# 22 modulation tiles summed earlier on VectorE, with three slots in the even input projection

**Profile.** How to read it: one execution, slowest core, us unless ns; L and a number is a source line. 1 busy time by engine, 2 the same in 40 slices (tenths; PEclk the granted TensorE clock), 3 DMA queues, 4 the chain that set the end, 5 groups by cost and what they waited for, 6 DMA issues and landing times. The chain is left out here.

```text
span 2861.5 us, 34715 instructions
## 1 busy us (share of the span) xinstructions
PE 2615.2 (91%) x12926; PEld 1702.5 (59%) x12926; DVE 1592.2 (56%) x3138; ACT 650.0 (23%) x1415; POOL 157.6 (6%) x179
## 2 busy tenths in 40 slices
PE   6999899999999999889688799999899898799998
PEld 4888788998478888667544333333488544233332
DVE  4887577776678777676536133334544723233334
ACT  4132365655211110011231100000212512000000
POOL 0000223221000000000100000000000000000000
PEclk8999899999999999999888999999999999999999
DMA  8322211110754236424147999999522048999998
GB/s 319 119 81 74 90 45 30 34 42 7 273 184 149 88 117 214 148 91 140 44 177 299 412 419 419 419 419 419 212 91 74 1 195 353 419 419 419 419 420 349
DMA packets 114131, 618.48 MB, mean 216 GB/s; under 512 B 13137, under 2 KB 13729, under 8 KB 64161
## 3 DMA queue, kind: packets, MB, share of 16 engines
q1 hardware_dynamic: 103680, 581.39, 51.8%
q0 software_dynamic: 8832, 30.44, 3.2%
q10 hardware_dynamic: 1440, 4.29, 0.4%
HBM read 606.51 MB, written 9.56 MB: 215 GB/s over the span
## 5 line engine op out<-in xcount | busy, mean ns | idle before, releaser
L3261 PE MATMUL bank<-arena 128*32 128x512 f32 (+2 forms) x2048 | 407.6, 613 | 40.0 <-DMA arena<-in_w 28.9
L524 PE MATMUL bank<-arena 128*128 128x256 f32 x1776 | 414.7, 387 | 29.8 <-ACT arena L492 13.4
L524 PEld LDWEIGHTS bank<-arena 128*128 128x128 f32 x1776 | 340.1, 193 | 102.3 <-issue 34.4
L3261 PEld LDWEIGHTS bank<-arena 128*32 128x32 f32 (+2 forms) x2048 | 134.9, 132 | 287.4 <-issue 276.5
L3289 PE MATMUL bank<-arena 128*32 128x512 f32 (+2 forms) x1024 | 210.3, 636 | 35.0 <-DMA arena<-in_w 32.7
L3303 PE MATMUL bank<-arena 128*128 128x512 f32 x448 | 219.7, 614 | 5.5 <-DVE arena L3424 1.8
L264 PE MATMUL bank<-arena 128*128 128x512 f32 (+1 forms) x608 | 213.0, 505 | 0.9 <-PEq L2700 0.9
L3438 DVE SCALAR_TENSOR_TENSOR arena<-bank,arena 128x512 f32<-128x512 f32 x224 | 168.3, 751 | 75.9 <-PE bank L3303 63.9
L337 DVE SCALAR_TENSOR_TENSOR arena<-arena 128x1024 f32<-128x1024 f32 x128 | 155.2, 1243 | 39.5 <-DMA arena<-in_mods 39.2
L264 PEld LDWEIGHTS bank<-arena 128*128 128x128 f32 x608 | 115.0, 190 | 96.1 <-issue 89.0
L3289 PEld LDWEIGHTS bank<-arena 128*32 128x32 f32 (+2 forms) x1024 | 69.3, 136 | 171.7 <-issue 167.0
(11 more groups left out here) (500 smaller groups left out, 3902.2 us busy)
## 6 DMA issues: line engine op xcount, KB each, us to landing
arena<-in_w SPq DMA_DIRECT2D x384, 1024.0 KB, 20.0
arena<-in_dense SPq DMA_DIRECT2D x180, 512.0 KB, 4.4
arena<-in_mods SPq DMA_DIRECT2D x128, 512.0 KB, 4.6
arena<-core_rows POOLq DMA_DIRECT2D x48, 256.0 KB, 3.9
arena<-in_xT SPq DMA_DIRECT2D x2, 2048.0 KB, 11.0
token_rows<-arena ACTq DMA_DIRECT2D x8, 512.0 KB, 5.9
arena<-c_row_silu SPq DMA_DIRECT2D x5, 512.0 KB, 4.4
gdn_gate<-arena POOLq DMA_DIRECT2D x8, 256.0 KB, 2.7
```

Of the source, the lines that this page charges most:

```text
L524: mm = pe.matmul(out, w[:, k, :], x[:, k, :], start=(k == 0), stop=(k == K1 - 1))
L3261: mm = pe.matmul(self.bank[2 + t][part, :], xT[i % 2][:, 2 * q + k, part], w[j][:, k, t, :], start=(q == 0 and k == 0), stop=(q == 3 and k ...
```

**Starting point.**

| what | value |
|---|---|
| time, median of 3 runs | 2868.09 us (2865.86 to 2870.88) |
| the profiled execution's own time | 2863.36 us |
| its span | 2861.5 us, granted PE clock 0.964 of full speed |
| busy: PE, DVE, ACT | 2615.2, 1592.2, 650.0 us |
| feed-forward, input product (830 to 1060 us): PE, DVE busy | 230.0, 181.4 of 230 us |
| feed-forward, output product (1060 to 1180 us): PE, DVE busy | 120.0, 88.3 of 120 us |
| even input projection (1225 to 1365 us): PE, DVE busy | 127.1, 96.3 of 140 us |
| even output projection and the start of the experts (1480 to 1580 us): PE, DVE busy | 84.9, 54.7 of 100 us |
| experts of the even layer, 1573 to 2003 us (page, slices 23 to 28) | 412 to 419 GB/s moved by the DMA engines |

**Reference program.**

```python
mod_l = jnp.split(s_lat @ w_mod[i] + b_mod[i], 6, axis=-1)      # first block
x_lat = x_lat + mod_l[2] * y_lat
x_lat = x_lat + mod_l[5] * conv_glu(modulate(...), ffn_w_in, ffn_conv_w, ffn_conv_b, ffn_w_out)
...
cond = jax.nn.silu(c)
for layer in range(DEPTH_2):                                      # even layer, odd layer
    mod = (cond @ ada_w[layer] + ada_b[layer])[:, None, :]
    shift1, scale1, gate1, shift2, scale2, gate2 = jnp.split(mod, 6, axis=-1)
    h = _rms(x, norm1_w[layer]) * (1 + scale1) + shift1
    y = _even_mixer(h, ...) if layer % 2 == 0 else _odd_mixer(h, ...)
    x = x + gate1 * y
    h = _rms(x, norm2_w[layer]) * (1 + scale2) + shift2
    x = x + gate2 * _hier_moe(h, ...)
```

**Patch.** The first tiles of the stages move: first mixer's output projection 22 tiles (was 21), feed-forward 75 (was 54), of which 37 beside its input product (was 22) and 38 beside its output product (was 32); even input projection 12 (was 16) with three slots in place of one; even output projection 3 (was 21). In the feed-forward's input product the eight slots become four, in an area that is filled only later. In the even input projection two loads are issued at the start, the third when the first pair of tiles is done, and the others from the seventh weight tile on.

```diff
@@ -58,8 +58,8 @@
 
 
 NMODS = 128
-MOD_SETS = (0, 37, 91)
-MOD_PARTS = {"project": (0, 3), "finish": (16, 7), "ffn_in": (37, 8), "ffn_out": (59, 4), "even_in": (91, 1), "even_out": (107, 3)}
+MOD_SETS = (0, 38, 113)
+MOD_PARTS = {"project": (0, 3), "finish": (16, 7), "ffn_in": (38, 4), "ffn_out": (75, 4), "even_in": (113, 3), "even_out": (125, 3)}
 TILE0, _n = {}, 0
 for _name, _count in DENSE:
     TILE0[_name] = _n
@@ -309,9 +309,11 @@
     def mod_slot(self, n):
 
         part, first, slots, i = self.mod_place(n)
-        at = {"project": 16384, "finish": 25600, "ffn_in": 25600, "ffn_out": KD * L + KF * L + 2048,
-              "even_in": 35520, "even_out": 5120}[part]
-        return self.cols(self.free0 + at + D * i, D)
+        at, step = {"project": (16384, D), "finish": (25600, D), "ffn_in": (25600 + 7 * L // 2, KF // 2 * L // 2),
+                    "ffn_out": (KD * L + KF * L + 2048, D), "even_in": (11264, D), "even_out": (5120, D)}[part]
+        if part == "even_in" and i == 2:
+            return self.cols(self.free0 + 35520, D)
+        return self.cols(self.free0 + at + step * i, D)
 
     def mod_row(self, n):
 
@@ -1422,7 +1424,7 @@
                 sp.dma_start(self.x, self.ins["xT"].rearrange("p (k t) -> p k t", k=KD)).then_inc(x_in, 16)
                 for m in range(KD):
                     self.load_until(sp, w0 + m + 1)
-                    for n in range(23 + 3 * m, min(26 + 3 * m, 37)):
+                    for n in range(23 + 3 * m, min(26 + 3 * m, 38)):
                         self.mod_load(sp, n)
 
             @block.scalar
@@ -1445,10 +1447,10 @@
                 dve.wait_ge(self.mod_row_loaded(16), 64)
 
                 def beside(m):
-                    for n in range(16 + 3 * m, 19 + 3 * m) if m < 7 else []:
+                    for n in range(16 + 3 * m + (m > 0), 20 + 3 * m) if m < 7 else []:
                         self.mod_sum(dve, n)
                     if m == 6:
-                        self.mod_keep(dve, 16, 37).then_inc(kept, 1)
+                        self.mod_keep(dve, 16, 38).then_inc(kept, 1)
                         dve.wait_ge(kept, 1)
                         self.gains(dve, self.S("norm2_g"), self.mod["lat"][:, 32:40])
 
@@ -1583,7 +1585,7 @@
         added, squared, gains, totals, weights, both = (self.sem("final_" + n) for n in
                                                         ["added", "squared", "gains", "totals", "weights", "both"])
         lat, even = self.mod["lat"], self.mod["even"]
-        mods_kept, quiet = self.sem("ffn_mods_kept"), [t for t in range(21) if t not in (5, 9, 10, 15, 16)]
+        mods_kept, turns = self.sem("ffn_mods_kept"), [1 if t in (5, 10, 15, 16) else 2 for t in range(21)] + [0]
         job = (h, self.x, L, self.norm_r[0], self.mod["g1"], lat[:, 24:32])
         g2, r1, r12, inv, tmp = self.mod["tmp"][:, 0:KD], self.norm_r[0], self.norm_r[1], self.norm_sq[0], self.norm_sq[1]
         left, right = slice(0, N2), slice(N2, L)
@@ -1605,22 +1607,23 @@
             @block.sync
             def _(sp):
                 self.clear_past(sp)
-                self.mod_row_load(sp, 37)
-                for n in range(37, 45):
+                self.mod_row_load(sp, 38)
+                for n in range(38, 42):
+                    if n == 41:
+                        sp.wait_ge(scaled, KD)
                     self.mod_load(sp, n)
                 for m in range(KF):
                     self.load_until(sp, w0 + 2 * m + 2)
-                    for n in (45 + 2 * m, 46 + 2 * m):
-                        if n < 59:
+                    for n in (42 + 2 * m, 43 + 2 * m):
+                        if n < 75:
                             self.mod_load(sp, n)
                 sp.wait_ge(made, KF)
-                for n in range(59, 63):
+                for n in range(75, 79):
                     self.mod_load(sp, n)
                 for t in range(KF):
                     self.load_until(sp, w1 + t + 1)
-                    for n in (63 + 2 * quiet.index(t), 64 + 2 * quiet.index(t)) if t in quiet else []:
-                        if n < 91:
-                            self.mod_load(sp, n)
+                    for n in range(79 + sum(turns[:t]), min(79 + sum(turns[:t + 1]), 113)):
+                        self.mod_load(sp, n)
 
             @block.tensor
             def _(pe):
@@ -1734,7 +1737,7 @@
                     act.wait_ge(added, k + 1)
                     act.activation(h[:, k, :], self.x[:, k, :], ACT.Square).then_inc(squared, 1)
                 act.wait_ge(totals, 1)
-                self.mods_until(act, 91)
+                self.mods_until(act, 113)
                 self.act.after(act, act.activation(r1, self.bank[0][:, :], ACT.Ln, scale=1.0 / D, bias=self.C("eps")))
                 act.activation(inv, r1, ACT.Exp, scale=-1.0).then_inc(weights, 1)
                 act.wait_ge(weights, 1)
@@ -1809,8 +1812,8 @@
                     dve.tensor_tensor(a[:, m, :], cv[m % 2], a[:, m, :], ALU.mult).then_inc(acts, 1)
                     if m >= J:
                         j = m - J
-                        if j == 0:
-                            self.mods_until(dve, 59)
+                        if j == 7:
+                            self.mods_until(dve, 75)
                         dve.wait_ge(acts, m + 1)
                         input_sums(a[:, j, left], a[:, j, right], a[:, m, left], a[:, m, right],
                                    [at[:, i, j, :] for i in range(4)], 4 + 4 * j)
@@ -1837,9 +1840,9 @@
                     if m >= 1:
                         glu(m - 1)
                     if m == 0:
-                        dve.wait_ge(self.mod_row_loaded(37), 16)
-                    for n in (37 + 2 * m, 38 + 2 * m):
-                        if n < 59:
+                        dve.wait_ge(self.mod_row_loaded(38), 16)
+                    for n in (38 + 2 * m, 39 + 2 * m):
+                        if n < 75:
                             self.mod_sum(dve, n)
                 glu(KF - 1)
                 def sum_squares(k):
@@ -1883,11 +1886,10 @@
                         sum_squares(k)
                     if t + 2 < KF:
                         out_sums(t + 2)
-                    if t in quiet:
-                        for n in (59 + 2 * quiet.index(t), 60 + 2 * quiet.index(t)):
-                            self.mod_sum(dve, n)
+                    for n in range(75 + sum(turns[:t]), 75 + sum(turns[:t + 1])):
+                        self.mod_sum(dve, n)
                     if t == 20:
-                        self.mod_keep(dve, 37, 91).then_inc(mods_kept, 1)
+                        self.mod_keep(dve, 38, 113).then_inc(mods_kept, 1)
                 dve.wait_ge(mods_kept, 1)
                 self.gains(dve, self.S("norm1_2", 0, 8), even[:, 8:16], self.S("final_g"))
                 dve.wait_ge(weights, 1)
@@ -1911,11 +1913,15 @@
                 self.clear_past(sp)
                 for m in range(len(dsts)):
                     self.load_until(sp, w0 + m + 1)
-                    if name == "even" and m < 16:
-                        if m == 0:
-                            self.mod_row_load(sp, 91)
-                            sp.wait_ge(odd, 2)
-                        self.mod_load(sp, 91 + m)
+                    if name == "even" and m == 0:
+                        self.mod_row_load(sp, 113)
+                        self.mod_load(sp, 113)
+                        self.mod_load(sp, 114)
+                    if name == "even" and m == 2:
+                        sp.wait_ge(odd, 2)
+                        self.mod_load(sp, 115)
+                    if name == "even" and 6 <= m < 15:
+                        self.mod_load(sp, 110 + m)
 
             @block.tensor
             def _(pe):
@@ -1952,9 +1958,12 @@
 
                 def mods(m):
                     if m == 2:
-                        dve.wait_ge(self.mod_row_loaded(91), 16)
-                    if m >= 2:
-                        self.mod_sum(dve, 89 + m)
+                        dve.wait_ge(self.mod_row_loaded(113), 16)
+                    if 2 <= m < 13:
+                        self.mod_sum(dve, 111 + m)
+                    if m == 15:
+                        self.mod_sum(dve, 124)
+                        self.mod_keep(dve, 113, 125)
 
                 for i in range(pairs):
                     combine(dve, i, lambda n: side(i, n))
@@ -2019,14 +2028,11 @@
             def _(sp):
                 sp.dma_start(self.router(), self.ins["w_route"][layer].rearrange("p (k m) -> p k m", k=KD)).then_inc(self.router_loaded, 16)
                 if layer == 0:
-                    self.mod_row_load(sp, 107)
-                    for n in range(107, 110):
+                    self.mod_row_load(sp, 125)
+                    for n in range(125, NMODS):
                         self.mod_load(sp, n)
                 self.load_until(sp, w0 + KD, ahead=0)
                 self.early_experts(sp, layer)
-                if layer == 0:
```

(14 more changed lines are left out.)

**Effect.** New time over old: 0.9885, so faster.

The changed kernel takes 2833.2 us (2831.65 to 2837.07, 4 runs) against 2867.8 us (2865.86 to 2870.88, 4 runs): ratio 0.9885, 95% interval 0.9873 to 0.9897, so 34.6 us less, between 29.5 and 36.4 us by the interval.

What follows compares the result with a forecast made beforehand. PE was taken to bound every stage touched, except where made to wait. The terms -11 - 6 + 1 = -16 us gave 2852 us, range 2845 to 2859.

Steps and rivals of the forecast that it cites:

- Even output projection, forecast -11 us: Even output projection: three tiles loaded ahead of the experts end the waits, 8.6, 1.4 and about 0.9 us, so -11 us.
- The experts follow whole: Experts behind the even output projection: they start when it ends, stream at up to 419 GB/s, and shift whole.
- Even input projection, forecast -6 us: Even input projection: three slots uncouple sums and weight loads from waits; -6 us of PE's 9.3 us, twelve sums remaining.
- Feed-forward, forecast +1 us: Feed-forward: 21 more sums of about 1.2 us on DVE, mostly hidden; +1 us allowed.
- fall behind by 0.3 us a round: Feed-forward input product, later rounds: two sums exceed DVE's idle 2.10 us; some 2 us lag over seven rounds, buffered.
- PE waits for DVE nowhere in this stage: Feed-forward: PE was said to wait for DVE nowhere there before the change.
- The one more sum in the first mixer's projection: First mixer's output projection: one extra sum, for which nothing more was allowed.

**Why the prediction was right in direction and too small.**

The forecast was -16 us; the time fell by 34.6 us (2867.8 to 2833.2), and the stages by 31.4 us in the profiled executions. The main cause is the even input projection, which went from 151.8 to 132.7 us, 19.2 us less: with one slot, tiles and weight loads came late, so that DVE was late and PE waited for it, and at its end a sum, a load and another sum ran when PE had nothing left to do. The second is the even output projection, 81.2 to 70.3 us, where a tile stood in the queue behind six expert loads. The forecast had the second right and gave the first a third of its size. Put back one at a time, the one slot, the two sums at the end and 18 of the tiles of the output projection cost 13.9, 7.7 and 12.1 us of kernel time, 33.7 of the 34.6 us together.

*Even output projection, forecast -11 us: right, 10.95 us.* Six expert loads of 1 MB lay ahead of the fourth tile in SP's order, so DVE stood 19 us, the residual additions behind its sum freed PE's banks late, and PE idled 8.6 us and came back slow. With the 21 tiles put back in this stage it takes 81.04 us, and the kernel 2845.3 us; with the same 21 tiles loaded ahead of the expert weights the stage takes 70.27 us. So the order of the loads was the whole cost, and moving the sums away was one way to mend it: with 21 tiles left there in the new order the kernel takes 2835.1 us. The Trainium skill, "DMA: Bandwidth & Descriptors", section "Queues, rings and completion order", says that each DMA engine takes a queue's descriptors in ring order. The traces agree: the tile that was issued behind six expert loads reached DVE 16.5 us after its issue (1477.39 less 1460.93), the one issued ahead of them after 4.5 us (1462.06 less 1457.52).

*The experts follow whole: right.* They took 503.6 us after 504.2 us; nothing was given back.

*Even input projection, forecast -6 us: this is the step that failed. It measured -19.2 us, and the term was too small in three ways.* It was read from two of PE's waits for DVE, 6.0 and 3.3 us, and a third of those was held back because twelve sums remain in DVE's chain.

First, nearly all of it came back: the two waits fell to 0.9 us. Twelve sums were not too much for DVE; what made it late was its waits for loads. With one slot and the same twelve sums the stage takes 143.8 us, 11.1 us more than with three slots, and DVE waits 9.4 us for tiles and 11.0 us for weight loads that SP holds behind them.

Second, waiting has a price beside itself. PE's busy time in the stage fell from 132.2 to 129.1 us for the same products. Half of these 3.1 us are there with one slot as well (130.6 us): a group of 32 matmuls that a wait cuts in two took 5.35 and 1.99 us in place of 7.07 us. The other half is a slow spell of the kernel before: behind a wait of 2.48 us, 32 matmuls took 8.87 us, with a granted clock of 0.50 in part of them, and 7.18 us after the change.

Third, the stage does not end with PE, and this part the forecast put at nothing. The stretch whose waits were summed ended at 1365 us and the stage at 1371.8 us: behind PE's last matmul came a sum, a load into the only slot and a sum, and the whole core waited, 7.4 us for PE, where 0.95 us remain. The diff drops these sums from the end (sums up to the sixteenth weight tile, none behind the last pair), and the forecast did not follow that line. With two sums and the load between them put back there alone, the stage takes 138.6 us, 5.9 us more, and the kernel 2840.9 us.

The two runs account for 17.0 of the 19.2 us. The rest fits what the traces show of the kernel before: 1.5 us of the slow spell and 0.7 us by which its wait at the end was longer than in the run. No run isolates these two.

*Feed-forward, forecast +1 us: right that it hardly costs, -0.2 us.* It took 21 sums and 23 us more of DVE's time, and PE waited 0.4 us for DVE in its two products. The forecast had DVE fall behind by 0.3 us a round, to be taken up by the buffers. In six rounds without idle time it took 12.13 us a round where PE takes 12.11 us, so the buffers were hardly tried. With 18 of the sums taken out again the stage takes 425.26 us, the same. That PE waits for DVE nowhere in this stage was not right as said: behind the products it waits 8.2 us for DVE, before and after the change alike. The one more sum in the first mixer's projection cost nothing, 79.8 us before and after. The Trainium skill, "Perfetto Trace Analysis", section "Tensor Engine Instruction (MATMUL, LD_WEIGHTS)", says that DVE's queue is strict first in, first out. The traces agree: in the even output projection before the change DVE did nothing else in the 19 us for which it waited for a tile. That is why the same sum is free in one stage and dear in another: in the feed-forward DVE waited for no tile, and the sum cost its 1.2 us out of time that was idle; in the even projections a late tile held back, for up to 19 us in the output projection, the additions that PE needed.

*The range* held only the errors of the terms that had been written down. It had no room for one that had been left out.

**What to carry to other kernels.**

A piece of side work costs what its engine cannot hide: before counting its busy time, ask what it waits for, what stands behind it in that engine's order, and what its load stands behind in the queue. Read the waits of a stage up to the first instruction of the next one, not up to the last of the engine that bounds it; side work behind the last useful instruction lies on the path in full. And try the order of the loads before moving the work: in the even output projection one swap of two loops did what moving 18 tiles did, within 2 us of kernel time.

**What the runs showed that was not expected.**

A gap in PE's work cost more than itself. In the even output projection of the kernel before, behind the idle 8.59 us, the next four matmuls took 1.97 us (1.08 us without the gap) and the next 32 took 15.42 us (14.03 us), 2.3 us together; the granted clock of the stage was 0.94 with the gap and 1.00 without it, and 0.50 (1.2 GHz) during those four.

A modulation sum that started while GpSimd worked took three times as long. In the even input projection, one sum started 0.9 to 1.0 us after a GpSimd operation on 128x2048 values and took 4.00 us in the kernel before and 3.86 us with one slot put back, where the others take 1.22 us; PE then waited 1.56 and 1.72 us for the combination behind it. With three slots the sum starts 0.17 us ahead of that operation and takes 1.22 us. Only these two of the six profiled kernels, the two with one slot, show it. So some of what the one slot cost seems to lie in when this sum ran; no run separates the two.

Issuing six expert loads some 35 us later in the even output projection lengthened the stage of the experts by 1.4 us only (505.5 against 504.1 us, one execution each), though its DMA engines are busy 0.99 of the time. In that run the six loads still fell within the projection: in its last 15 us the engines moved 394 GB/s, about 6 MB.

The stretch ahead of the first stage touched, the same code in all six profiled kernels, took 714.7 to 719.7 us. Part of it may go with the granted clock: between 350 and 400 us it was 1.00 in the kernel before and 0.94 to 0.97 in the other five; the rest stays open. A difference of that size between two spans says nothing by itself, and the cut by stages is what made the 31.4 us readable.
